# Narrower waits in most stages, norm parts one ahead, attention factors between blocks, and the query projection's weights in places of their own

### What does this kernel compute?

```python
def short_conv_layer(x, c, ...):                      # layer a
    h = rmsnorm(x, g) * (1 + scale) + shift           # shift, scale, gate = silu(c) @ mod_w + b
    b_gate, c_gate, u, z = split(h @ w_in, 4)
    y = b_gate * causal_dwconv(c_gate * u) * silu(z)
    return x + gate * (y @ w_out)

def stick_breaking_layer(x, c, k, v, ...):            # layer b, 16 heads of 64; k, v = split(hkv @ w_kv, 2)
    q, z = split((rmsnorm(x, g) * (1 + scale) + shift) @ w_qz, 2)
    s = q @ k.T / 8, masked;  a = exp(log_sigmoid(s) + reversed exclusive cumsum(log_sigmoid(-s)))
    return x + gate * (((a @ v) * silu(z)) @ w_out)

def second_block(x, c, ...):
    h = rmsnorm(x, g1) * (1 + scale1) + shift1        # mod = silu(c) @ w_ada + b_ada, six parts
    qa, ka, va, qd, kd, vd, ga, gd = split(h @ w_in)
    out_a = banded softmax attention (8 heads, window 128, ALiBi, a sink per head)
    out_d = differential attention (4 heads, two maps each, ALiBi), rmsnorm
    merged = sigmoid(ga) * (out_a @ w_swa) + sigmoid(gd) * (out_d @ w_diff)
    x = x + gate1 * (merged @ w_out)
    x = x + gate2 * conv_ffn(rmsnorm(x, g2) * (1 + scale2) + shift2)
    return rmsnorm(x, final_g)

reference = second_block(rmsnorm(stick_breaking_layer(short_conv_layer(x))))
```

### What does the change do?

`older(s, n)` is the count of a semaphore less n: an instruction that waits for it leaves its n last predecessors on its own engine out of the wait. Some thirty waits for the whole count become `older(..., 1)` or go away. Apart from these:

- the split weights of the first three query units lie in rows of `opB` (`APART`), two of these units have the upper banks, the splits of the last value unit and the first query unit change places, and GpSimd alone splits them;
- from the query units on, the sum of a modulation is taken after the second half of its unit;
- in the norms ScalarE makes `hn` of a part before the high part of the part ahead of it;
- in the banded attention the sum and the reciprocal of a step's factor stand between the blocks of the next step's scores, and ScalarE's copy of an output stands after the second of four exponentials;
- the loads of head 0 are issued on ScalarE's queue, with semaphores of their own.

```diff
 
 
-AFTER_PAIR = {U_QZ + 2: "b"}
+APART = (U_QZ, U_QZ + 1, U_QZ + 2)
+SPLIT_ORDER = {U_QZ - 1: U_QZ, U_QZ: U_QZ - 1}
 
...
-UPPER = {u + i for u in QUADS for i in range(2, 6)} | set(OPENING)
+UPPER = {u + i for u in QUADS for i in range(2, 6)} | set(OPENING) | set(APART[1:])
...
+        def apart(u, part):
+
+            return opB[:, 0, 2 * (u - APART[0]) + part, :].rearrange("p (k n) -> p k n", n=P)
+
         def weight(u, part, k):
 
+            if u in APART:
+                return apart(u, part)[:, k, :]
             if u in ASIDE:
...
+            if u in APART:
+                return w_raw[:, s], apart(u, 0), apart(u, 1)
...
@@ -579,6 +588,10 @@
             total[id(s)] = now(s) + by
             if name:
                 names[name] = now(s)
+
+        def older(s, n):
+
+            return now(s) - n
 
         def at(*name):
 
...
@@ -1030,6 +1071,8 @@
                     act.activation(p, p, ACT.Exp, bias=small[:, MX + c:MX + c + 1], scale=-2.0 ** -(n + 1),
                                    accum_out=small[:, RS + c:RS + c + 1]).then_inc(act_done, 1)
                     step(act_done, "sec_e", x, 0)
+                    if b == 1 and y is not None:
+                        swa_high(y)
                 c = x % 4 * 4
                 act.activation(small[:, RI + c:RI + c + 4], small[:, MX + c:MX + c + 4],
                                ACT.Exp, bias=small[:, SINK + n:SINK + n + 1]).then_inc(act_done, 1)
...
@@ -1104,12 +1147,14 @@
                     factor_exp(half_at(t, RMS_LAG))
                 if x is not None:
                     copies(x)
+                y = valued_at(t - 1)
+                if y is not None and not (y < SWA_STEPS and y % 4 >= 2):
+                    y = None
                 if t < SWA_STEPS:
-                    exps(t)
+                    exps(t, y)
                 elif not values_first(t):
                     rows_exp(t)
-                y = valued_at(t - 1)
-                if y is not None and y < SWA_STEPS and y % 4 >= 2:
+                if t >= SWA_STEPS and y is not None:
                     swa_high(y)
                 if squared_at(t) is not None:
                     square(squared_at(t))
...
+                    if x and b == 1:
+                        swa_total(x - 1)
+                    if x and b == 2:
+                        swa_reciprocal(x - 1)
                 dve.wait_ge(dve_done, now(dve_done))
                 dve.tensor_scalar(m, m, 2.0 ** -(n + 1), small[:, NSINK + n:NSINK + n + 1], ALU.mult, ALU.min).then_inc(dve_done, 1)
                 step(dve_done, "sec_p", x, 0)
...
 
+            def swa_total(x):
+                c = x % 4 * 4
+                r = small[:, RI + c:RI + c + 4]
+                dve.wait_ge(act_done, at("sec_e", x, 0))
+                dve.wait_ge(dve_done, older(dve_done, 1))
+                dve.tensor_tensor(r, r, small[:, RS + c:RS + c + 4], ALU.add).then_inc(dve_done, 1)
+                step(dve_done, "swa_total", x)
+
+            def swa_reciprocal(x):
+                c = x % 4 * 4
+                r = small[:, RI + c:RI + c + 4]
+                dve.wait_ge(dve_done, at("swa_total", x))
+                dve.reciprocal(r, r).then_inc(dve_done, 1)
+                step(dve_done, "swa_r", x)
+
             def swa_norm(x):
                 c = x % 4 * 4
                 r = small[:, RI + c:RI + c + 4]
-                dve.wait_ge(act_done, at("sec_e", x, 0))
-                dve.wait_ge(dve_done, now(dve_done))
-                dve.tensor_tensor(r, r, small[:, RS + c:RS + c + 4], ALU.add).then_inc(dve_done, 1)
-                step(dve_done)
-                dve.wait_ge(dve_done, now(dve_done))
-                dve.reciprocal(r, r).then_inc(dve_done, 1)
-                step(dve_done)
-                dve.wait_ge(dve_done, now(dve_done))
+                if x == SWA_STEPS - 1:
+                    swa_total(x)
+                    swa_reciprocal(x)
+                dve.wait_ge(dve_done, at("swa_r", x))
                 for b in range(NQ):
                     p = prob[x % PROBS][:, b * 2 * P:(b + 1) * 2 * P]
                     dve.tensor_scalar(p, p, r[:, b:b + 1], None, ALU.mult).then_inc(dve_done, 1)
...
@@ -1466,8 +1498,8 @@
                 if u == U_QZ + 4:
                     spill(0)
                 if u == U_BOUT + 2:
-                    for h in range(HEADS):
-                        head_loads(h)
+                    for h in range(1, HEADS):
+                        head_loads(sp, h)
                 if u == U_BOUT + 3:
                     weights(u)
                     reload(0)
...
-                if u not in AFTER_PAIR:
-                    pool.wait_ge(w_in[u % 2], at("w_in", u))
-                    if u - 2 in OPENING:
-                        pool.wait_ge(pe_done, at("unit", u - 4, 1))
-                    elif u >= 2 and u not in OPENING and u - 2 not in NO_UNIT and u - 2 not in AHEAD:
-                        pool.wait_ge(pe_done, at("unit", u - 2, 1))
-                    pool.wait_ge(pool_done, now(pool_done))
-                    pool.tensor_copy(hi, raw).then_inc(pool_done, 1)
-                    step(pool_done)
-                if u in AFTER_PAIR:
-                    pool.wait_ge(act_done, at("tile_hi", u))
+                if u in APART:
+                    raw, hi, lo = blocks(u)
+                pool.wait_ge(w_in[u % 2], at("w_in", u))
+                if u == U_QZ + 3:
+                    pool.wait_ge(dve_done, at("lo", "b", 13))
+                if u == U_QZ + 4:
+                    pool.wait_ge(pe_done, at("unit", u - 6, 1))
+                elif u - 2 in OPENING or u - 2 in APART:
+                    pool.wait_ge(pe_done, at("unit", u - 4, 1))
+                elif u in APART:
+                    pool.wait_ge(pe_done, at("unit", U_KV + 1, 1))
+                elif u >= 2 and u not in OPENING and u - 2 not in NO_UNIT and u - 2 not in AHEAD:
+                    pool.wait_ge(pe_done, at("unit", u - 2, 1))
+                pool.wait_ge(pool_done, now(pool_done))
+                pool.tensor_copy(hi, raw).then_inc(pool_done, 1)
+                step(pool_done)
                 pool.wait_ge(pool_done, now(pool_done))
                 pool.tensor_tensor(lo, raw, hi.bitcast(F32), ALU.subtract).then_inc(pool_done, 1)
                 step(pool_done, "split", u)
...
-                    split(u)
+                    split(SPLIT_ORDER[u] if u in SPLIT_ORDER else u)
                 if u == U_BOUT + 1:
                     stick_pool()
 
...
-                    former = u - (4 if u - 2 in OPENING else 2)
+                    former = u - (4 if u - 2 in OPENING or u - 2 in APART[1:] else 2)
                     pe.wait_ge(reader(former), at("free", former))
+                if u == APART[2]:
+                    pe.wait_ge(act_done, at("v_hi", U_QZ - 1))
                 for hf in halves:
                     rhs = lambda part, k: op_in[:, part, k, hf * HALF:(hf + 1) * HALF]
-                    product(PS[:, bank(u, hf), :], w_hi[:, s], w_lo[:, s], rhs, UNITS[u][3], 0, ("unit", u, hf), ready, hf, norms)
+                    hi_w, lo_w = (apart(u, 0), apart(u, 1)) if u in APART else (w_hi[:, s], w_lo[:, s])
+                    product(PS[:, bank(u, hf), :], hi_w, lo_w, rhs, UNITS[u][3], 0, ("unit", u, hf), ready, hf, norms)
                     if len(halves) == 1:
                         names[("unit", u, 1 - hf)] = names[("unit", u, hf)]
                     if turned is not None and hf == 0:
                         turn_v(pe, turned)
-                    if u in MOD_SUM_IN and hf == halves[-1 if u < U_AOUT else 0]:
+                    if u in MOD_SUM_IN and hf == halves[-1 if u < U_AOUT or u > U_QZ else 0]:
                         if u - 2 in OPENING:
                             pe.wait_ge(reader(u - 2), at("free", u - 2))
                         mod_sum(MOD_SUM_IN[u])
...
-                    pe.wait_ge(reader(u - 2), at("free", u - 2))
-                if u >= 2:
-                    pe.wait_ge(reader(u - 1), at("free", u - 1))
+                pe.wait_ge(reader(u - 2), at("free", u - 2))
                 for hf in range(2):
                     for k in range(KC):
                         pe.wait_ge(dve_done, at("h_" + ready, k, hf))
                         for s in (u % 2, 1 - u % 2):
-                            for n, (w, part) in enumerate(((w_hi, 0), (w_lo, 0), (w_hi, 1))):
-                                ins = pe.matmul(PS[:, 2 * s + hf, :], w[:, s, k, :],
+                            for n, (w, part) in enumerate(((0, 0), (1, 0), (0, 1))):
+                                ins = pe.matmul(PS[:, bank(u + (s != u % 2), hf), :], weight(u + (s != u % 2), w, k),
                                                 op_in[:, part, k, hf * HALF:(hf + 1) * HALF],
                                                 start=(k == 0 and n == 0), stop=(k == KC - 1 and n == 2))
...
 
-            def act_part(n, x, shift):
+            def act_hn(n, x, shift):
```

(96 more changed lines are left out.)

17 lines of the change are left out of this document (4 added, 13 removed).

### What does the profiler show before the change?

One profiled execution on the slowest core, in us unless ns is written; L12 is line 12 of the kernel. 1 busy time (PEld: TensorE's weight loads), 2 busy tenths in 40 slices (PEclk: granted clock), 3 DMA queues, 4 the chain that ended last, 5 costly groups with the idle time before them and its releaser, 6 DMA issues.

```text
span 2677.9 us, 34202 instructions
## 1 busy us (share of the span) xinstructions
PE 2578.6 (96%) x12391; PEld 2152.3 (80%) x12391; DVE 1508.8 (56%) x2083; ACT 1075.3 (40%) x1865; POOL 882.8 (33%) x627
## 2 busy tenths in 40 slices
PE   5999999999899999999999997899998999999998
PEld 4888887888787799988788887778876888888887
DVE  5675665640423466657863436876578777771212
ACT  5200002521400488865643436771265545440000
POOL 2233331022233466640432220243102333335664
PEclk8999999999999999999999999999999999999999
DMA  6344444353256544444353338415242333339833
GB/s 248 92 147 128 150 130 134 95 186 113 102 207 187 144 107 105 109 134 126 126 189 127 118 104 204 163 58 173 79 142 95 111 111 110 111 117 322 282 94 120
DMA packets 377268, 374.78 MB, mean 140 GB/s; under 512 B 36323, under 2 KB 284556, under 8 KB 376972
## 3 DMA queue, kind: packets, MB, share of 16 engines
q1 hardware_dynamic: 346844, 303.91, 38.1%
q10 hardware_dynamic: 30256, 68.69, 6.9%
HBM read 286.55 MB, written 85.98 MB: 139 GB/s over the span
## 4 chain that ended last, share of the span: by engine, by line
PE 80%; DVE 9%; ACT 4%; DMA 4%; issue 2%; SPq 1%; POOL 1%; ACTq 0%; DVEq 0%; POOLq 0%
PE PS L1793 30%; PE PS L1878 23%; PE PS L1947 8%; PE PS L811 5%; PE PS L789 2%; PE PS L2018 2%; DMA mod_raw<-in_w_ada 2%; PE PS L1837 1%; PE PS L775 1%; PE PS L774 1%; PE PS L1860 1%; DVE opBf L3017 1%; ACT opBf L2161 1%; PE PS L934 1%; PE PS L1992 1%
## 5 line engine op out<-in xcount | busy, mean ns | idle before, releaser
L1793 PE MATMUL PS<-opA,w_hi 128*128 128x512 f32 x2176 | 679.1, 392 | 3.0 <-POOL w_lo L1596 3.0
L1793 PEld LDWEIGHTS PS<-opA,w_hi 128*128 128x128 f32 x2176 | 410.0, 188 | 89.1 <-POOL w_lo L1596 3.4
L1793 PE MATMUL PS<-opA,w_lo 128*128 128x512 f32 x1088 | 424.5, 390 | 0.0
L1591 POOL CAST w_hi<-w_raw 128x1024 fp32r<-128x1024 f32 (+1 forms) x117 | 124.5, 1064 | 782.3 <-PE PS L1793 463.2
L1878 PE MATMUL PS<-opB,Xr 128*128 128x512 f32 x1120 | 307.9, 392 | 10.5 <-ACT M L2340 10.5
L1596 POOL TENSOR_TENSOR w_lo<-w_raw,w_hi 128x1024 fp32r<-128x1024 f32 (+1 forms) x118 | 285.5, 2420 | 35.6 <-ACT w_hi L2220 26.2
L1878 PE MATMUL PS<-opA,Xr 128*128 128x512 f32 x980 | 274.0, 390 | 1.3 <-DVE M L3041 1.2
L2673 DVE SCALAR_TENSOR_TENSOR M<-mod_raw,small,M 128x512 f32<-128x512 f32 x168 | 177.4, 1056 | 144.2 <-DMA mod_raw<-in_w_ada 82.9
L1878 PEld LDWEIGHTS PS<-opB,Xr 128*128 128x128 f32 x1120 | 211.7, 189 | 56.1 <-ACT M L2340 11.7
L1793 PEld LDWEIGHTS PS<-opA,w_lo 128*128 128x128 f32 x1088 | 205.2, 189 | 42.3 <-issue 0.2
L1878 PEld LDWEIGHTS PS<-opA,Xr 128*128 128x128 f32 x980 | 183.5, 188 | 40.5 <-DVE M L3041 2.1
(11 more groups left out here) (266 smaller groups left out, 4755.2 us busy)
## 6 DMA issues: line engine op xcount, KB each, us to landing
mod_raw<-in_w_ada SPq DMA_DIRECT2D x96, 256.0 KB, 2.9
z_dram<-opB ACTq DMA_DIRECT2D x44, 512.0 KB, 3.9
w_raw<-in_a_w_in SPq DMA_DIRECT2D x32, 512.0 KB, 4.6
hin<-q_dram SPq DMA_DIRECT2D x64, 256.0 KB, 5.9
w_raw<-in_w_down SPq DMA_DIRECT2D x32, 512.0 KB, 4.0
opA<-z_dram SPq DMA_DIRECT2D x60, 256.0 KB, 5.1
mod_raw<-in_b_mod_w SPq DMA_DIRECT2D x48, 256.0 KB, 2.8
X<-x_dram SPq DMA_DIRECT2D x24, 512.0 KB, 6.8
```

What stands on the lines that cost most here:

```text
L1591: pool.tensor_copy(hi, raw).then_inc(pool_done, 1)
L1793: ins = pe.matmul(ps, w[:, k0 + k, :], rhs(part, k0 + k), start=(k == 0 and n == 0), stop=(k == chunks - 1 and n == 2))
```

### How fast was the old version?

| | us |
|---|---|
| median of three runs (2678.25 to 2681.57) | 2678.81 |
| the profiled execution's own time | 2679.75 |
| its span in the trace | 2677.9 |
| TensorE (PE) busy | 2578.6 (96%) |
| VectorE (DVE) busy | 1508.8 (56%) |
| ScalarE (ACT) busy | 1075.3 (40%) |
| GpSimd (POOL) busy | 882.8 (33%) |

### What was expected?

TensorE, busy 2578.6 of 2677.9 us, was taken as the bound, leaving its 99 idle us and reduced-clock stretches to gain. Terms 6 + 3 + 6 + 1.5 = 16.5 us took 2678.8 to about 2662 us, range 2652 to 2671.

### Faster or slower?

The edit cost 0.97% of the run time.

The change makes the kernel slower: 2705.89 us against 2679.24 us, four runs each, ratio 1.0097 (95% interval 1.0085 to 1.0109), or 26.7 us more. The forecast was 2662 us.

A forecast was written before the change was run, and what follows sets the result against it.

The forecast's parts named there:

- The relaxed waits and the norms: Norms and the very end: the remaining relaxed waits together gain 1.5 us.
- called ScalarE the pace: Query projection: ScalarE needs about 1.5 us per normalised part, TensorE about 1.36, so only 6 of 7.3 us count.
- The stalled norms: Norms: the copy delayed by one part stalls the other norms, eating all the gain, 2683 us with the late loads.
- the way to the other side: Load order and swapped splits, about 4 us each, plus stalled norms give 2683 us; slower by over 0.2% 0.03.
- The size of the narrower waits: Norms and the very end: each remaining relaxed wait gives some hundredths of a microsecond.
- Places of their own for the split weights of three query units: Query projection: removes TensorE's waits of 4.3 and 3.0 us; 6 us counted, clock recovery included.
- The modulation's sum half a unit later: Query projection: the sum of the modulation, moved half a unit later, loses its 2.9 us wait: 3 us.
- The banded attention: 1622 to 1687 us: earlier output copy and factor operations off the chain recover 6 of 9.5 idle us.
- The early loads of head 0: Head loads: issuing them early removes no wait that the rows show: 0 us.
- The sum, 16.5 us: Whole kernel: 6 + 3 + 6 + 1.5 = 16.5 us gained, from 2678.8 to about 2662 us.
- the 9 us forecast for the query projection and the modulation: Query projection: 6 us for the split weights' own places and 3 us for the later modulation sum.

The follow-up runs named there:

- the kernel without the loop: Changed kernel with only the norm order put back (high part right behind hn of the same part): 2656.97 us, ratio 0.9915 to the kernel before.
- xn out of the circle: Whole change, but VectorE makes xn two parts ahead of the rest in place of one: 2675.24 us, ratio 0.9981 to the kernel before.

### Why was the prediction wrong?

The main cause of the 26.7 us is one edit that had no term of its own in the prediction and stood at most in its 1.5 us of small gains: ScalarE makes the high part of a norm part only after hn of the next one. VectorE takes the rest of a part (from the high part) and only then makes the xn two parts on. Before, the circle was high part, rest, xn, hn, high part, and went on by two parts a turn, so both engines overlapped, and a part took 1.58 us. With the high part one behind, the same circle goes on by one part a turn. From start to start its steps are 0.65 us from high part to rest, 0.61 to xn, 0.72 to hn and 0.72 to the next high part, in sum 2.70 us, and 2.70 us is the spacing in the trace. With nothing but this order put back, the changed kernel took 2657.0 us in place of 2705.9. The old kernel with this order alone took 2730.1 us in place of 2680.6. So the order costs about 49 us, and the rest of the change gains 23.6 us (2680.6 less 2657.0).

Point by point:

- **The relaxed waits and the norms, 1.5 us of gain.** This step failed, in sign and size. The prediction took each wait by itself and never followed a part around both engines once the order was new. It had even put ScalarE's work on a part (0.82 and 0.63 us) beside TensorE's 1.36 us and called ScalarE the pace. With the new order neither is, since the circle over both engines, 2.70 us, is longer than the work of either. Before, a part took 1.58 us, which is ScalarE's 0.85 us from hn to high part and 0.73 us from there to the next hn. The stalled norms were named only as a part of the way to the other side, put at 2683 us, and "slower" was given a chance of 0.03.
- **The size of the narrower waits.** The prediction put some hundredths of a microsecond on each. Without the loop they are worth more: hn starts 0.53 to 0.62 us behind the start of the high part ahead of it in place of 0.73, and with the norm order put back a part takes about 1.42 us in place of 1.58.
- **Places of their own for the split weights of three query units, 6 us.** The mechanism was right: both waits for split weights, 4.3 and 3.0 us, are gone. In the changed kernel the stretch up to the pair shortens by 5.0 us, but then the pair waits 14.2 us for norm parts and lasts 42.8 us in place of 25.2. With the norm order put back it lasts 24.6 us and starts 9.3 us earlier than before, 4.0 us of them gained ahead of the first quad (four units multiplied together behind a norm, at 518 us). How much of this is the places' own share wasn't run by itself.
- **The modulation's sum half a unit later, 3 us.** The prediction took the wait of one sum, 2.9 us, as gone. That sum waits no longer in the changed kernel, but the next two do: 4.2 us in all, and 4.5 with the norm order put back. In the code the first step of the next modulation waits for TensorE's sum of the one before, so a later sum also starts the next round of loads and steps later. Its eight steps then take from 840.8 to 874.5 us and from 876.5 to 914.0, and TensorE's sums follow at once. The steps wait for their loads, as the chain that ended last shows in the kernel with the norm order put back, by turns a load and the step that takes it in:

```profile
865.67 6.10 DMA mod_raw<-in_w_ada
871.79 0.76 DVE M L2719
872.57 4.19 DMA mod_raw<-in_w_ada
876.79 0.76 DVE M L2719
```

- **The banded attention, with the copy of an output ahead of two exponentials and the factor between the blocks, 6 us.** Right: its scores take 58.5 us in place of 64.0 in the changed kernel. With its order put back too, the kernel without the loop takes 6.8 us more, 4.6 of them in this stretch. TensorE's wait for the rest of an output, 0.2 us with the new order, is then 2.7 us. Whether the copy or the factor does it isn't shown.
- **The early loads of head 0, 0 us.** The traces put none of TensorE's waits down to these loads, before or after; their move wasn't run by itself.

The sum, 16.5 us, is 7.1 us below the 23.6 us that the change brings without the loop. From the trace of the kernel before to that of the changed kernel with the norm order put back, 4.0 us are gained ahead of the first quad, 8.2 from there to the stick-breaking scores and 7.8 in the banded and the differential attention, 20.0 of 24.9 in all. So 8.2 of the 9 us forecast for the query projection and the modulation came, though the modulation's 3 did not. The 1.5 us for the relaxed waits look too small. But the kernel that has the attention's order put back as well, with the same code up to the first quad, reached it 2.5 us later, and no run takes the share of these waits by itself. The sum missed the one term, some 49 us, that outweighs all of them.

The Trainium skill, "Perfetto Trace Analysis", section "Optimization Strategy", says that a gap repeating evenly on the engine that should be full can mean too few buffers. The 1.04 us gap here repeats evenly, and its cause is an order of instructions; buffers are the second limit. With xn out of the circle two shared slots of hn still hold a part at 2.18 us, and a norm whose hn has a place for every part goes on at 1.24 to 1.46 us.

### What carries over to other kernels?

Before two engines' orders are shifted against each other, write down for one item the circle of instructions that crosses between them, add the start-to-start times, and divide by the number of items that one turn advances. In this kernel the pace was the larger of this quotient and of the busier engine's own start-to-start time per item, 1.58 us on ScalarE before. A shift of one item halved the divisor and made the 1.58 us a part into 2.70. A later instruction on an engine that seems to have room, as the high part on ScalarE here, is free only as long as nothing that the engine itself needs next hangs on it.

### What did the runs show of the hardware?

Two instructions of ScalarE or VectorE that follow each other overlapped here by about a tenth of a microsecond when the second didn't wait for the first. A rest of 0.69 us is followed by an xn 0.61 us after its start in the changed kernel, and 0.72 us after it where the wait stands; an hn of 0.82 us is followed by a high part after 0.72 us, and after 0.85 us where that part needs this hn. The Trainium skill, "ScalarE: Activation LUTs", section "What ACT_TABLE_LOAD costs", puts the overlap of back-to-back activations at about 93 ns, and the 0.10 us here agrees. The Trainium skill, "VectorE: DVE Perf Modes", section "The DRAIN you can't avoid", says that in a test of eight copies a semaphore after each cost nothing extra; here the wait for the operation just ahead costs 0.11 us from start to start, and the measurement decides. The same section adds that an operation that isn't held starts earlier. The xn that starts 0.61 us after the rest, 0.08 us before the rest ends, is such a start.
